# Bidirectional HGRN2 and gated-convolution layer: a slot's keys, gates, decays, queries and the gate's adaLN product redone on other engines

## The diff under test

- The TensorE transposes of the keys and ScalarE's copy of them go. SyncE issues two transposing DMAs per slot, `turn_F` and `turn_G`, from `kh` to `ktF` and `ktG`; the outer products of the two directions get a PSUM bank each.
- The gates are one `Silu` each, straight to `cgt` and `ymixT`; the two VectorE products behind the former `Sigmoid` go.
- The decays come from `Tanh` with scale 0.5. GpSimd makes 1 - f from it (`key_gates`), and `Ln` and the keys read that.
- The queries are multiplied by VectorE straight from PSUM (`queries`); ScalarE's copy and GpSimd's two products go.
- The gate's adaLN product is weighted and summed on GpSimd in slots 1 to 8 (`gate_piece`); in slot 10 two fp32 products with ones sum it over partitions. Before, TensorE did 16 fp32 products in slots 1 to 3.
- TensorE's order in a slot: gt, g, outer G, scores, z0, scores, z1, outer F, h, cg, heads, v, sum of squares, bg, q. GpSimd puts `gate_out` before `states_G` and `key_gates` before `states_F`. VectorE puts `branch_gate` and `queries` last in a slot. ScalarE puts the second pair of `Exp` behind `squares`. `sq` gets a tile of its own.

```diff
-                kinds = [("gt", m)] * CV + [("g", n)] * P1 + [("z0", n)] * P1 + [("z1", n)] * P1 + [("q", n)] * P1 + \
-                    [("h", m)] * CV + [("v", n)] * P1 + [("cg", m)] * CV + [("one", t)] * (t >= 0) + [("bg", m)] * CV
+                kinds = [("gt", m)] * CV + [("g", n)] * P1 + [("z0", n)] * P1 + [("z1", n)] * P1 + [("h", m)] * CV + \
+                    [("cg", m)] * CV + [("v", n)] * P1 + [("one", t)] * (t >= 0) + [("bg", m)] * CV + [("q", n)] * P1
+                if s == S_GA:
+                    kinds += [("ga", hf) for hf in range(NHALF)]
...
-        freed_by = {"gt": "v_t2", "g": "v_sil", "z0": "a_s0", "z1": "a_s1", "q": "a_q", "h": "a_hs", "v": "a_v", "cg": "v_u",
-                    "one": "a_rl", "bg": "v_t3", "out": "v_yt"}
+        freed_by = {"gt": "a_sgt", "g": "a_sgg", "z0": "a_s0", "z1": "a_s1", "h": "a_hs", "v": "a_v", "cg": "v_u",
+                    "one": "a_rl", "bg": "v_t3", "q": "v_q", "ga": "v_gate", "out": "v_yt"}
...
+            def proj_v(n, w, b):
+                bank = take_bank(e, "v", n)
                 for x in range(4):
+                    for j in range(KD):
+                        mm = e.matmul(bank[:, x * 128:(x + 1) * 128], lhsT=hT_own[:, b, j, x * 128:(x + 1) * 128],
+                                      rhs=w[:, 4, j, :], start=(j == 0), stop=(j == KD - 1))
+                mm.then_inc(S["p_v2"], 1)
...
+            def outer_G(t):
+                e.wait_ge(S["d_kG"], 16 * (t + 1))
+                e.wait_ge(S["a_v"], unit_of(t) + 1)
+                if t > 0:
+                    e.wait_ge(S["v_UG"], 4 * t)
+                for x in range(4):
+                    mm = e.matmul(PPG[:, x * 128:(x + 1) * 128], lhsT=ktG[:, x, :], rhs=vh[:, 4 * blk2(t) + x, :], start=True, stop=True)
                 mm.then_inc(S["p_PG"], 1)
...
+            def outer_F(n):
+                e.wait_ge(S["d_kF"], 16 * (n + 1))
                 e.wait_ge(S["a_v"], n + 1)
-                if t >= 0:
-                    e.wait_ge(S["v_UG"], 4 * t + 4)
                 if n > 0:
                     e.wait_ge(S["v_UF"], 4 * n)
                 for x in range(4):
-                    mm = e.matmul(PP[:, x * 128:(x + 1) * 128], lhsT=kt[:, 4 + x, :], rhs=vh[:, 4 * blk1(n) + x, :], start=True, stop=True)
+                    mm = e.matmul(PPF[:, x * 128:(x + 1) * 128], lhsT=ktF[:, x, :], rhs=vh[:, 4 * blk1(n) + x, :], start=True, stop=True)
                 mm.then_inc(S["p_PF"], 1)
...
-                if n >= 1:
-                    keysT(s, n - 1, t)
+                if t >= 0:
+                    outer_G(t)
+                    scores(t, 0)
                 if P1:
                     proj("z0", n, w[:, 1 + dF(hd)], b)
                 if t >= 0:
-                    outer_G(n - 1, t)
+                    scores(t, 1)
                 if P1:
                     proj("z1", n, w[:, 2 - dF(hd)], b)
-                if t >= 0:
-                    scores(t, 0)
                 if n >= 1:
-                    outer_F(n - 1, t)
-                if P1:
-                    proj("q", n, w[:, 0], b)
-                if t >= 0:
-                    scores(t, 1)
+                    outer_F(n - 1)
                 if CV:
                     proj("h", m, wv[:, 0], bm)
-                if P1:
-                    bank = take_bank(e, "v", n)
-                    for x in range(4):
-                        for j in range(KD):
-                            mm = e.matmul(bank[:, x * 128:(x + 1) * 128], lhsT=hT_own[:, b, j, x * 128:(x + 1) * 128],
-                                          rhs=w[:, 4, j, :], start=(j == 0), stop=(j == KD - 1))
-                    mm.then_inc(S["p_v2"], 1)
+                    proj("cg", m, wv[:, 2], bm)
                 if t >= 0:
                     heads_out(t)
-                if CV:
-                    proj("cg", m, wv[:, 2], bm)
+                if P1:
+                    proj_v(n, w, b)
                 if t >= 0:
                     sumsq(t)
                 if CV:
                     proj("bg", m, wv[:, 1], bm)
-                if 1 <= s <= 3:
-                    if s == 1:
-                        e.wait_ge(S["d_ga"], 16 * KD)
-                        e.wait_ge(S["v_rep"], 1)
-                        e.wait_ge(S["v_S"], 4)
-                    for j in range(3 * s - 3, min(3 * s, KD)):
-                        gate_ada(j)
+                if P1:
+                    proj("q", n, w[:, 0], b)
+                if s == S_GA:
+                    e.wait_ge(S["g_ga"], KD)
+                    for hf in range(NHALF):
+                        bank = take_bank(e, "ga", hf)
+                        e.matmul(bank[:, :], lhsT=ones_f[:], rhs=gacc[:, hf * HALF:(hf + 1) * HALF], start=True, stop=True).then_inc(S["p_ga"], 1)
...
-            def keys_copy(s, n, t):
-                e.wait_ge(S["p_kT2"], s)
-                if n > 0 and s > 1:
-                    e.wait_ge(S["p_PF"], min(n, U1))
-                if t > 0:
-                    e.wait_ge(S["p_PG"], t)
-                lo, hi = (0 if t >= 0 else 4), (8 if n < U1 else 4)
-                e.activation(out=kt[:, lo:hi, :], in_=KT[:, lo * 128:hi * 128].rearrange("p (a b) -> p a b", b=128), func=AF.Copy).then_inc(S["a_kt"], 1)
...
+            def exps(n, k):
+                d = dF(n // 4) if k == 0 else 1 - dF(n // 4)
+                e.wait_ge(S["v_sc2"], 4 * n + 2 * k + 2)
+                if n > 0:
+                    e.wait_ge(S["v_k"], 2 * n)
+                    e.wait_ge(S["v_q"], 2 * n)
+                e.activation(out=by_half(EP[:, k, :]), in_=b_view(k, d), func=AF.Exp).then_inc(S["a_ep"], 1)
+                e.activation(out=by_half(EN[:, k, :]), in_=b_view(k, d), func=AF.Exp, scale=-1.0).then_inc(S["a_en"], 1)
...
-                    e.activation(out=cgt[m % 2][:], in_=bank_of("gt", m)[:, :], func=AF.Sigmoid).then_inc(S["a_sgt"], 1)
+                    e.activation(out=cgt[m % 2][:], in_=bank_of("gt", m)[:, :], func=AF.Silu).then_inc(S["a_sgt"], 1)
                 if P1:
                     e.wait_ge(S["p_g"], n + 1)
-                    if n > 0:
-                        e.wait_ge(S["v_k"], 2 * n)
-                        e.wait_ge(S["g_q"], 2 * n)
-                    e.activation(out=sgg, in_=bank_of("g", n)[:, :], func=AF.Sigmoid).then_inc(S["a_sgg"], 1)
-                if n >= 1:
-                    keys_copy(s, n - 1, t)
-                if P1:
-                    e.wait_ge(S["p_z0"], n + 1)
-                    if n > 0:
-                        e.wait_ge(S["v_k"], 2 * n)
-                    e.activation(out=sg[:, 0, :], in_=bank_of("z0", n)[:, :], func=AF.Sigmoid, scale=-1.0).then_inc(S["a_s0"], 1)
-                    e.wait_ge(S["p_z1"], n + 1)
-                    e.activation(out=sg[:, 1, :], in_=bank_of("z1", n)[:, :], func=AF.Sigmoid, scale=-1.0).then_inc(S["a_s1"], 1)
-                    if n > 0:
-                        e.wait_ge(S["g_q"], 2 * n)
+                    if n == 4 * 4:
+                        e.wait_ge(S["g_ga"], KD)
+                    e.activation(out=ymixT[:, hd, b * 512:(b + 1) * 512], in_=bank_of("g", n)[:, :], func=AF.Silu).then_inc(S["a_sgg"], 1)
+                    for k in range(2):
+                        e.wait_ge(S[f"p_z{k}"], n + 1)
+                        if n > 0:
+                            e.wait_ge(S["v_k"], 2 * n)
+                        e.activation(out=sg[:, k, :], in_=bank_of(f"z{k}", n)[:, :], func=AF.Tanh, scale=0.5).then_inc(S[f"a_s{k}"], 1)
+                    if n == 0:
+                        e.wait_ge(S["g_bb"], 3)
                     else:
-                        e.wait_ge(S["g_bb"], 3)
-                    if n > 0:
-                        e.wait_ge(S["v_mr"], 4 * n)
+                        e.wait_ge(S["v_mr"], 2 * n)
                         e.wait_ge(S["a_en"], 2 * n)
                     for k in range(2):
-                        d = dF(hd) if k == 0 else 1 - dF(hd)
-                        e.wait_ge(S[f"a_s{k}"], n + 1)
-                        e.activation(out=lf_view(k), in_=by_half(sg[:, k, :]), func=AF.Ln,
-                                     scale=noml[:, d, hd:hd + 1], bias=1.0).then_inc(S["a_ln2"], 1)
-                    e.wait_ge(S["p_q"], n + 1)
-                    e.activation(out=qf[:], in_=bank_of("q", n)[:, :], func=AF.Copy).then_inc(S["a_q"], 1)
+                        e.wait_ge(S["g_kk"], 2 * n + k + 1)
+                        e.activation(out=lf_view(k), in_=by_half(sg[:, k, :]), func=AF.Ln, scale=-1.0, bias=1.0).then_inc(S["a_ln2"], 1)
...
+                    exps(n, 0)
                 if t >= 0:
                     squares(t)
                 if P1:
+                    exps(n, 1)
...
+            def queries(n):
+                hd, b = n // 4, blk1(n)
+                e.wait_ge(S["p_q"], n + 1)
+                if n >= 4:
+                    e.wait_ge(S["p_o"], n - 3)
+                for k in range(2):
+                    d = dF(hd) if k == 0 else 1 - dF(hd)
```

(147 more changed lines are left out.)

120 lines of the change are left out of this document (29 added, 91 removed).

## The computation

```python
h = rmsnorm(x, norm_w) * (1.0 + scale[:, None]) + shift[:, None]   # adaLN: silu(c) @ w_ada + b_ada -> shift, scale, gate
p = h @ w_in                                   # 1024 -> 5*1024 (q, i, zf, zb, gate) + 4*1024 (h, bg, cg, gate)
f = lb + (1.0 - lb) * sigmoid(z)               # decay, per direction; key = 1 - f, log decay = log(f)
# per head, both directions, in chunks: S_t = diag(f_t) S_(t-1) + k_t v_t^T ; o_t = S_t^T q_t
y_hg = rms(o) * onorm_w * silu(gate)
u = cg * h
y_cv = bg * conv3(u, w) * silu(gate_cv)        # three taps along rows of 64 tokens
x = x + gate[:, None] * (concat([y_hg, y_cv]) @ w_out)
out = rmsnorm(x, final_norm_w)
```

## The kernel as it stood

| | before |
|---|---|
| time, median of 3 (us) | 1061.58 |
| time, range (us) | 1061.24 to 1196.38 |
| span of the profiled execution (us) | 1059.7 |
| PE busy | 972.2 (92%) |
| DVE busy | 674.2 (64%) |
| ACT busy | 583.0 (55%) |
| POOL busy | 405.4 (38%) |
| PE busy in 500 to 600 us | 96.87 of 100 |
| DVE busy in 500 to 600 us | 78.81 of 100 |
| ACT busy in 500 to 600 us | 68.00 of 100 |
| POOL busy in 500 to 600 us | 51.37 of 100 |
| granted TensorE clock, mean of the core | 0.981 |

### One profiled run, no edit

How to read it: one execution, slowest core, us unless ns; L and a number is a source line. 1 busy time by engine, 2 the same in 40 slices (tenths; PEclk the granted TensorE clock), 3 DMA queues, 4 the chain that set the end, 5 groups by cost and what they waited for, 6 DMA issues and landing times.

```text
span 1059.7 us, 23051 instructions; the slowest of 8 cores (1056.1 to 1059.7 us)
## 1 busy us (share of the span) xinstructions
PE 972.2 (92%) x7312; PEld 591.9 (56%) x7312; DVE 674.2 (64%) x1184; ACT 583.0 (55%) x953; POOL 405.4 (38%) x549
## 2 busy tenths in 40 slices
PE   6987888888789999999999999999999999899996
PEld 6975666666644545555555555555555555444442
DVE  0025666666655568777787777877878778644443
ACT  2235666663345556766766666666666666422222
POOL 0242122230003236446355454554545546434432
PEclk9988999999989999999999999999999999899999
DMA  8869637630040003204105014022032023613332
GB/s 271 244 100 226 137 97 149 135 81 2 2 125 35 1 1 56 37 1 71 22 1 91 2 20 72 2 43 49 2 51 41 2 41 52 148 57 139 130 153 100
DMA packets 27877, 79.13 MB, mean 75 GB/s; under 512 B 2672, under 2 KB 2672, under 8 KB 26736
## 3 DMA queue, kind: packets, MB, share of 16 engines
q0 software_dynamic: 14800, 29.36, 18.1%
q1 hardware_dynamic: 12960, 48.29, 13.7%
HBM read 98.62 MB, written 8.39 MB: 101 GB/s over the span
## 4 chain that ended last, share of the span: by engine, by line
PE 57%; DVE 19%; issue 12%; POOL 5%; DMA 2%; ACT 2%; DVEq 1%; SPq 0%; POOLq 0%; ACTq 0%
PE pb L610 20%; PE pb L752 10%; PE pb L280 6%; PE pb L720 5%; PE pb L209 5%; DVE s_kh L949 4%; DVE s_W L383 4%; PE pb L202 3%; DVE s_UG L926 3%; DVE s_acc L959 2%; POOL s_qh L1133 2%; DMA s_xt<-x_own 2%; POOL s_SpG L1111 1%; DVE s_acc L962 1%; PE pb L244 1%
## 5 line engine op out<-in xcount | busy, mean ns | idle before, releaser
L610 PE MATMUL pb<-s_hT_own,s_wh 128*128 128x512 bf16 x1024 | 243.6, 382 | 1.2 <-DVE s_cgt L979 0.9
L610 PE MATMUL pb<-s_hT_own,s_wc 128*128 128x512 bf16 x1024 | 238.5, 381 | 2.1 <-DVE s_gate_bc L973 1.8
L610 PEld LDWEIGHTS pb<-s_hT_own,s_wc 128*128 128x128 bf16 x1024 | 96.1, 98 | 113.7 <-issue 15.2
L610 PEld LDWEIGHTS pb<-s_hT_own,s_wh 128*128 128x128 bf16 x1024 | 96.7, 98 | 103.1 <-issue 5.4
L1166 POOL TENSOR_SCALAR s_acc<-s_u,s_convw 128x512 f32<-128x512 f32 x32 | 29.9, 933 | 214.5 <-DVE s_u L1020 214.5
L752 PE MATMUL pb<-s_hT_own,s_ymixT 128*128 128x512 bf16 x384 | 89.7, 383 | 1.9 <-POOL s_ymixT L1123 1.2
L802 ACT ACT_TABLE_LOAD x32 | 41.1, 1283 | 87.2 <-PE pb L610 87.2
L339 ACT ACTIVATE s_W<-pb 128x512 f32<-128x512 f32 (+1 forms) x48 | 25.2, 526 | 77.1 <-DVE s_W L383 42.4
L752 PEld LDWEIGHTS pb<-s_hT_own,s_ymixT 128*128 128x128 bf16 x384 | 38.0, 99 | 49.0 <-issue 4.9
L912 DVE SCALAR_TENSOR_TENSOR s_UF<-s_UF,s_rF,pb 128x128 f32<-128x128 f32 x120 | 41.7, 347 | 35.8 <-POOL s_SpF L1098 19.3
L720 PEld LDWEIGHTS pb<-s_wh,s_hT_own 128*128 128x128 bf16 x1024 | 59.9, 98 | 7.5
(11 more groups left out here) (156 smaller groups left out, 2016.9 us busy)
## 6 DMA issues: line engine op xcount, KB each, us to landing
s_wh<-w_hd POOLq DMA_DIRECT2D x8, 1280.0 KB, 12.7
s_W<-w_ss SPq DMA_DIRECT2D x8, 1024.0 KB, 9.6
s_xt<-x_pre SPq DMA_DIRECT2D x16, 512.0 KB, 12.3
s_xt<-x_own SPq DMA_DIRECT2D x16, 512.0 KB, 7.7
s_wc<-w_cv POOLq DMA_DIRECT2D x8, 1024.0 KB, 10.9
s_wc<-x_own SPq DMA_DIRECT2D x11, 512.0 KB, 3.3
out<-s_wc SPq DMA_DIRECT2D x11, 512.0 KB, 2.7
s_wpa<-w_pa POOLq DMA_DIRECT2D x8, 512.0 KB, 15.8
```

What stands on the lines that cost most here:

```text
L610: mm = e.matmul(bank[:, :], lhsT=w[:, j, :], rhs=hT_own[:, b, j, :], start=(j == 0), stop=(j == KD - 1))
```

## Forecast, written ahead of the run

TensorE bounds the slots at 18.75 us, with VectorE's loop of about 18.4 us next. Gains of 0.3 us a slot, 8 us in all, plus 12 + 3 + 3 us outside: 26 us, giving 1036 us, range 1011 to 1072.

## On the chip

The edit cost 10.7% of the run time.

The changed kernel took 1175.95 us (median), against 1061.58 us before: the ratio is 1.107, with a 95% interval of 1.1045 to 1.1093. The forecast was 1036 us, range 1011 to 1072. Executions in which the cores of a die were slower at a lower granted clock (up to 1196.38 us before and 1251.07 us after) are left out of every ratio.

A forecast was written before the change was run, and what follows sets the result against it.

The forecast's parts named there:

- the way to a slower kernel: Transposing DMAs near a slot's end: a pair 2 us too late in every slot loses up to 56 us, about 1090 us.
- 12 us of gain: Gate's fp32 products off TensorE: all 32 take about 14 us, four come back in slot 10, net 12 us.
- the taps: Convolution's products on VectorE: 1552 ns beside GpSimd's query products, able to come down towards 732 ns with GpSimd idle there.
- 3 us of gain: Outside the full slots: some 4 us of transposes and waits in first and last slots, within the 12 + 3 + 3 us.
- VectorE's loop: From q's end through u near 15 us, then bg and q 3.5 us: a loop of about 18.4 us a slot.
- the 8 us counted as gain: Full slots: 0.3 us gained in each, 8 us in all, out of at most 27 us removed from TensorE.
- one slot of 18.75 us: Starting slot length, bound by TensorE: 520.17 - 501.42 = 18.75 us, with only 0.5 us of waiting for the shared bank.
- the eight transposes and the wait for a shared bank: Removed from TensorE: 0.46 us and 0.5 us a slot, about 1 us in each of 28 full slots, 27 us at most.
- the key gates as a lengthening: GpSimd's key gates stand before the states and ScalarE's Ln and lengthen the chain; no size of their own given.

## Looking back

### Why the prediction was wrong

**The main cause.** The kernel became 110 us slower, above all because GpSimd's weight loads (1.0 to 1.3 MB, issued near the head of a slot, twice in four slots) ran at the same time as the transposing DMA of the second direction's keys, which SyncE issued within half a microsecond of them. Alone such a DMA landed in 2.4 us; beside a load it took up to 11.9 us (9.7 in each of two that were looked at), TensorE stood still for mostly 4 to 5.5 us each time, 60 us in 14 slots, and its granted clock fell behind the wait (0.55 of full speed, 8 matmuls in 3.36 us, not 1.89). Slots with a load took about 25 to 27 us against 19. With the same loads issued some microseconds later, behind the outer product that reads those keys, the waits were 1.8 us and the profiled execution took 1090.7 us in place of 1169.9: 79 us of the 110 (median of the runs 1091.2 us, ratio to the kernel before 1.029, 1.0273 to 1.0305). With no transposing DMA at all, and the rest of the change kept, it took 1088.8 us. The gate's product (19 us) and the last stage (8 to 11 us), both below, make up nearly all of the rest.

**The step that failed first.** The forecast put the transposing DMAs at no cost in its sum, and named them as the way to a slower kernel if the pair were late in every slot, at about 1090 us. That the second transpose can be late was right, and its condition was missed: not its own length, which fits (2.4 us, with 5.2 us from its issue until TensorE could use it), but what else moves at that moment. The page before had it: loads that take 10.9 and 12.7 us from issue to landing, two in four slots. And a wait costs more than its own length when the clock falls behind it, a term which the sum did not have: with the loads moved the waits fell by 58 us and the span by 79.

**The gate's product, mis-sized and of the wrong sign.** The forecast gave 12 us of gain for taking the gate's adaLN product from TensorE. Its sum on GpSimd ran next to VectorE's scans, which have two SBUF operands, and one scan went from 0.69 to 2.78 us, in the loop that bounds a slot. With the loads moved, the stretch from slot 1 to slot 9 took 179.3 us with it on GpSimd and 160.0 us with it on TensorE: a loss of 19 us. In it, slots 2 to 4 are 4.4 us shorter without the product on TensorE, and slots 5 to 9 are 23.7 us longer. That the forecast treated GpSimd's time as free there is the fault; it had used the very same interference, in the other direction, for the taps (the convolution's products on VectorE). With the product put back on TensorE alone, and the waits for the keys still there, the kernel took 1173.5 us, not to be told from the changed kernel's 1175.95. On six cores of that run's profiled execution the stretch was some 11 us shorter, and a part of this was lost again later; the two others ran at a granted clock of 0.79 there, against 0.91 to 0.94.

**The last stage.** 3 us of gain were counted; there was a loss. SyncE works in order, and a transposing DMA which waited for a later outer product stood ahead of the stores and loads of x, so GpSimd waited 15.4 us once. With the last two transposing DMAs behind the first stores this stretch fell from 150.7 us (153 to 155 on the other cores) to 143; before the change it had taken 140.5.

**The loop of a slot: right in kind, and its gain was not there.** That VectorE's loop becomes the bound was forecast: queries, taps, finish (the output's norm), states, masks, scans and u, near 15 us, then bg and q on TensorE, 3.5 us, together about 18.4 us a slot. With the loads, the gate and SyncE's order repaired TensorE does wait for u, and in a slot looked at the two parts take 15.4 and 3.8 us. The slots last 19.0 us on average, as they did before (nineteen of them 361.6 and 361.0 us), so the 8 us counted as gain from 0.3 us a slot were nothing; the forecast had started from one slot of 18.75 us, where most lasted 19.0. The taps fell from 1552 to 734 ns, as asked. But the eight transposes and the wait for a shared bank, 1 us a slot taken from TensorE, were given back as a wait of 1.4 us for u, and this kernel took 1061.3 us, ratio 0.9999 (0.9987 to 1.001). Only with u computed between the pairs of scans and the squares ahead of the first exponentials did a slot fall to 18.0 to 18.8 us, and the kernel to a ratio of 0.980 (0.9733 to 0.9859). What holds VectorE's part long is in part a wait of 2.4 us a slot for GpSimd's scaled states (0.4 before), a term that the forecast did not have (of GpSimd's work it named the key gates as a lengthening, without a size); no run took it away.

**How small transfers lose to large ones.** While both ran, the DMA engines moved 352 packets of the load (2 KB) and 351 of the transpose (256 bytes) in 4 us. With the load cut in packets of 0.5 KB the kernel took 1129.0 us and the wait for the keys was 30.3 us in place of 60.1. The Trainium skill, "DMA: Bandwidth & Descriptors", section "Queues, rings and completion order", says that each DMA engine goes round its queues packet by packet. The counts are in keeping with that: the one for one is what such a round gives, and the transpose then stands behind about 2 KB of the load for each of its own 256 bytes. That the wait shrinks with the load's packets supports it. What is open is why smaller packets gave only half of the wait back.

### What to carry to other kernels

Before putting a transfer on the path between two engines, look at what bulk transfers are in flight at the moment of its issue, not only at its own length: here the median landing was 4.2 us and the maximum 11.9. A bulk load with slots of slack belongs behind the consumer of the small transfer. And work taken from the busiest engine is a gain only if no chain of the others, with its buffer's release, is as long as the slot already; fp32 work on GpSimd beside VectorE work with two SBUF operands can be part of that chain.

### What the runs showed of the hardware

- A transposing DMA of 128x512 bf16 from SBUF to SBUF takes 2.4 us from issue to landing when alone, four of them moved 0.52 MB in 2176 packets (544 each), and SyncE is held 1.17 us to issue one.
- Beside a load with 2 KB packets the two queues went packet for packet (352 and 351 in 4 us), and the landing was 9.7 us and at most 11.9.
- A VectorE scan of 128x260 fp32 went from 0.69 to 2.78 us beside a GpSimd sum of 2.48 us, and the taps went from 1552 to 734 ns when GpSimd no longer multiplied the queries beside them.
- After 4.90 us without work TensorE was granted 0.55 of its full clock from 0.7 us behind the wait on, for 3.3 us; until the end of the wait it had 1.00.
- In one execution two cores were granted a clock of 0.79 from 400 to 500 us and the six others 0.91 to 0.94; slots of the same kernel lasted 21.3 us on the two and 18.7 us on the six.
